# A block-diagonal causal convolution that reads its input in place, with its weights spread to 128 columns, inverse square roots as powers on GpSimd, and a new order of work

### What does this kernel compute?

```python
hn = rmsnorm(h, norm_mix_g)
za, zg, zu, zv = jnp.split(hn @ w_in + b_in, [512, 1024, 1536], axis=-1)
a = za * jax.nn.sigmoid(zg)                       # GLU, 512 channels
a = causal_depthwise_conv(a, conv_w, conv_b)      # 31 taps, per channel
conv_out = jax.nn.silu(layernorm(a, conv_ln_g, conv_ln_b))
u = jax.nn.gelu(zu)
v = layernorm(jax.nn.gelu(zv), gm_ln_g, gm_ln_b)
gm_out = u * (causal 128x128 mixing of v per head and chunk, plus b_s)
h = h + jnp.concatenate([conv_out, gm_out], axis=-1) @ w_out
h = h + cross_attention(rmsnorm(h, norm_xa_g), rmsnorm(mem, mem_norm_g), ...)
h = h + swiglu(rmsnorm(h, norm_ffn_g), w_gate_up, w_down)
return rmsnorm(h, final_norm_g)
```

### Which lines change?

The copies (`windows`) go. The Toeplitz weights of a channel group become 128 wide and block-diagonal, spread from the compact form by four masks (`expand` on VectorE, `spread` on ScalarE) instead of two, and two matmuls that accumulate read `aTT` directly, once one block earlier and once in place. The first channel group is convolved before the last GLU product, the others between v, u and the next v. The inverse roots of rows 8 to 15, of the halo and of v's LayerNorm become an addition and a power of -0.5 on GpSimd, and the squares of rows 8 to 11 stand between the first sigmoids. The GLU transposes keep their code. The loads of Toeplitz blocks 2 and 3 and of the second half of `w_uv` move in GpSimd's order.

```diff
-    k.tbd_t = [tile("tbd%d" % i, at, [128, 32, 2, 64], BF16) for i, at in enumerate((R4, R4 + 8 * KB, R6))]
+    k.tbd_t = [tile("tbd%d" % i, at, [128, 32, 2, 128], BF16) for i, at in enumerate((R4 + 16 * KB, R4, R2))]
     k.tbd_t.append(k.tbd_t[0])
-    k.win = [tile("win%d" % i, at, [128, 2, 2, 64, 32], BF16) for i, at in enumerate((R4 + 16 * KB, R2))]
...
-    k.ytmp = [tile("ytmp%d" % i, R6 + 10 * KB + 2 * KB * i, [128, 512], F32) for i in range(2)]
+    k.ytmp = [tile("ytmp%d" % i, (R6 + 6 * KB if i < 2 else R4 - 4 * KB) + 2 * KB * i, [128, 512], F32) for i in range(4)]
...
-def windows(eng, k, g, part):
-    def block_before(c, n, lo, hi, sem):
-        eng.dma_start(out=k.win[c // 2][0:64, c % 2:c % 2 + n, g, lo:hi, :],
-                      in_=k.aTT[64 * g:64 * g + 64, c:c + n, lo:hi, :]).then_inc(sem, 16)
...
-    windows(sp, k, 0, "third")
-    windows(sp, k, 0, "last")
...
+    def inverse_root(out, mean, eps, *key):
+        np_, n = out.shape[0], out.shape[1]
+        i = pool.tensor_scalar(out=k.safe_t[0:np_, 0:n], in0=mean, scalar1=eps, scalar2=None, op0=ALU.add)
+        i.then_inc(k.safe.sem, k.safe.hit(*key))
+        pool.wait_ge(k.safe.sem, k.safe.count(*key))
+        return pool.tensor_tensor(out=out, in0=k.safe_t[0:np_, 0:n], in1=k.power_t[0:np_, 0:n], op=ALU.pow)
+    def finish1(lo, hi):
+        pool.wait_ge(k.stat.sem, k.stat.count(0, hi - 1))
+        i = inverse_root(k.rstd_t[:, 0, lo:hi], k.stat_t[:, 0, lo:hi], RMS_EPS, "rows", hi)
+        i.then_inc(k.prstd.sem, k.prstd.hit(hi))
+        pool.wait_ge(k.prstd.sem, k.prstd.count(hi))
+    def rstd_v(t):
+        pool.wait_ge(k.mv.sem, k.mv.count(t, 3))
+        if t >= 2:
+            pool.wait_ge(k.vh.sem, k.vh.count(t - 2, 3))
+        i = inverse_root(k.rsv_t[t % 2][:], k.mv_t[t % 2][:, :, 1], LN_EPS, "v", t)
+        i.then_inc(k.rsv.sem, k.rsv.hit(t))
+        pool.wait_ge(k.rsv.sem, k.rsv.count(t))
...
-    pool.wait_ge(k.rstd.sem, k.rstd.count("halo"))
+    pool.wait_ge(k.power.sem, k.power.count())
+    finish1(8, 10)
+    finish1(10, 12)
+    pool.wait_ge(k.stat.sem, k.stat.count("halo"))
+    i = inverse_root(k.stath[0:32, 8:9], k.stath[0:32, 0:1], RMS_EPS, "halo")
+    i.then_inc(k.hrstd.sem, k.hrstd.hit())
+    pool.wait_ge(k.hrstd.sem, k.hrstd.count())
...
-    windows(pool, k, 1, "first")
-    pool.wait_ge(k.tbda.sem, k.tbda.count(0, 1))
-    pool.dma_start(out=k.tc[:, 0], in_=k.tz_d[:, 2]).then_inc(k.ld_tz[1], 16)
-    windows(pool, k, 1, "third")
-    pool.wait_ge(k.tbd.sem, k.tbd.count(1, 1))
-    pool.dma_start(out=k.tc[:, 1], in_=k.tz_d[:, 3]).then_inc(k.ld_tz[2], 16)
+    finish1(12, 14)
+    finish1(14, 16)
     for i in range(4):
         pool.wait_ge(k.tr_x[i], 16)
+    pool.wait_ge(k.tbda.sem, k.tbda.count(0, 1))
+    pool.wait_ge(k.tbd.sem, k.tbd.count(0, 3))
+    pool.dma_start(out=k.tc[:, 0], in_=k.tz_d[:, 2]).then_inc(k.ld_tz[1], 16)
     pool.dma_start(out=k.w_uv[:, 4:8, :], in_=w_in_v[:, 4:8, 1024:2048]).then_inc(k.ld_win["uv1"], 16)
-    windows(pool, k, 1, "last")
-    for j in range(4):
-        b, n = k.r1.find("C", 3, j)
-        pool.wait_ge(b.full, n + 1)
+    pool.wait_ge(k.tbda.sem, k.tbda.count(1, 1))
+    pool.wait_ge(k.tbd.sem, k.tbd.count(1, 3))
+    pool.dma_start(out=k.tc[:, 1], in_=k.tz_d[:, 3]).then_inc(k.ld_tz[2], 16)
+    rstd_v(0)
+    pool.wait_ge(k.y.sem, k.y.count(3, NT1 - 1))
...
+    rstd_v(1)
     mixed(0)
+    rstd_v(2)
     mixed(1)
...
+    rstd_v(3)
     conv_squares(2)
     mixed(2)
     conv_squares(3)
...
+    def conv(ch):
+        four = k.r1.take4("C", ch)
+        for b, n in four:
+            if n:
+                pe.wait_ge(b.out, n)
+        pe.wait_ge(k.tbda.sem, k.tbda.count(ch, 1 if ch < 2 else 0))
+        pe.wait_ge(k.tbd.sem, k.tbd.count(ch, 3))
+        pe.wait_ge(k.aT.sem, k.aT.count(NT1 - 1, ch))
+        for r in range(32):
+            b, n = four[r // 8]
+            for own in range(2):
+                i = pe.matmul(b.half[:, r * 64:(r + 1) * 64], lhsT=k.tbd_t[ch][:, r, own, :],
+                              rhs=k.aTT[:, ch, own:own + 64, r], start=(own == 0), stop=(own == 1))
+            if r % 8 == 7:
+                i.then_inc(b.full, 1)
...
+            if t == 3 and c == 3:
+                pe.wait_ge(k.aT.sem, k.aT.count("halo"))
+                conv(0)
...
-        for r in range(32):
-            b, n = four[r // 8]
-            for g in range(2):
-                i = pe.matmul(b.half[64 * g:64 * g + 64, r * 64:(r + 1) * 64], lhsT=k.tbd_t[ch][:, r, g, :],
-                              rhs=k.win[ch // 2][:, ch % 2, g, :, r], start=True, stop=True)
-            if r % 8 == 7:
-                i.then_inc(b.full, 1)
...
+    conv_made(0)
+    conv(1)
+    pe.wait_ge(k.ld_win["uv0"], 16)
+    pe.wait_ge(k.ld_win["uv1"], 16)
+    v(0)
+    conv_made(1)
     u(0)
+    conv(2)
+    conv(3)
+    conv_made(2)
     v(1)
+    conv_made(3)
     mix(0)
     u(1)
...
+        root = 1.0 / 32 if si == 0 and g >= 8 else 1.0
+        i = act.activation(out=junk[:], in_=k.h[:, g, :], func=AF.Square, scale=root, accum_out=k.stat_t[:, si, g:g + 1])
...
     for c in range(4):
         sigmoid(0, c)
-    for g in range(8, 12):
-        square1(g)
+        square1(8 + c)
     act.wait_ge(k.ld_xh, 16)
     act.wait_ge(k.stat.sem, k.stat.n)
-    i = act.activation(out=k.junk1[0:32, :], in_=k.xhalo[0:32, :], func=AF.Square, accum_out=k.stath[0:32, 0:1])
+    i = act.activation(out=k.junk1[0:32, :], in_=k.xhalo[0:32, :], func=AF.Square, scale=1.0 / 32, accum_out=k.stath[0:32, 0:1])
     i.then_inc(k.stat.sem, k.stat.hit("halo"))
-    finish(0, 8, 12)
-    finish_h(0, 1, "halo", 32)
...
-    finish(0, 12, 16)
+    def conv_rows(ch):
+        for t in range(NT1):
+            out(k.r1, "C", ch, t)
+            i = act.activation(out=k.yT[:, ch, 32 + 512 * t:32 + 512 * (t + 1)], in_=k.ytmp[ch // 2 * 2 + t % 2][:],
+                               func=AF.Identity, bias=bias(16 + ch))
+            i.then_inc(k.y.sem, k.y.hit(ch, t))
...
-                spread(2, c)
-    for ch in range(4):
-        for t in range(NT1):
-            out(k.r1, "C", ch, t)
-            i = act.activation(out=k.yT[:, ch, 32 + 512 * t:32 + 512 * (t + 1)], in_=k.ytmp[(4 * ch + t) % 2][:],
-                               func=AF.Identity, bias=bias(16 + ch))
-            i.then_inc(k.y.sem, k.y.hit(ch, t))
+                    act.wait_ge(k.hsx.sem, k.hsx.count("gained"))
+                spread(1, c)
...
-    def rstd_v(t):
-        act.wait_ge(k.mv.sem, k.mv.count(t, 3))
-        if t >= 2:
-            act.wait_ge(k.vh.sem, k.vh.count(t - 2, 3))
-        i = act.activation(out=k.lnv_t[t % 2][:], in_=k.mv_t[t % 2][:, :, 1], func=AF.Ln, bias=LN_EPS)
-        i.then_inc(k.lnv.sem, k.lnv.hit(t))
-        act.wait_ge(k.lnv.sem, k.lnv.count(t))
-        i = act.activation(out=k.rsv_t[t % 2][:], in_=k.lnv_t[t % 2][:], func=AF.Exp, scale=-0.5)
-        i.then_inc(k.rsv.sem, k.rsv.hit(t))
...
+    b, n = k.r1.find("glu", NT1 - 1, "a", 3)
+    act.wait_ge(b.full, n + 1)
+    act.wait_ge(k.ld_tz[1], 16)
+    spread(2, 0)
+    conv_rows(1)
+    act.wait_ge(k.ld_tz[2], 16)
+    spread(3, 0)
     gelu_v(0)
-    rstd_v(0)
     gelu_u(0)
+    conv_rows(2)
+    conv_rows(3)
     gelu_v(1)
-    rstd_v(1)
     gelu_u(1)
...
+    def expand(ch, lo):
+        for m in range(lo, 4):
+            if m > lo:
                 dve.wait_ge(k.tbd.sem, k.tbd.count(ch, m - 1))
             i = dve.tensor_scalar(out=k.tbd_t[ch][:, :, :, 32 * m:32 * m + 32], in0=k.tc[:, ch % 2, :, :, :],
                                   scalar1=k.vec[:, 37 + m:38 + m], scalar2=None, op0=ALU.mult)
             i.then_inc(k.tbd.sem, k.tbd.hit(ch, m))
+    def conv_rows(ch):
+        for t in range(NT1):
+            if t == 0:
+                for j in range(4):
+                    full(k.r1, "C", ch, j)
+            if t >= 2:
+                dve.wait_ge(k.y.sem, k.y.count(ch, t - 2))
+            elif ch % 2:
+                dve.wait_ge(k.y.sem, k.y.count(ch - 1, t + 2))
+            b, n = k.r1.find("C", ch, t)
+            i = dve.transpose(out=k.ytmp[ch // 2 * 2 + t % 2][:].rearrange("p (b t) -> p b t", t=32),
+                              in_=b.half[:].rearrange("p (r b) -> p b r", b=64)[:, 16 * t:16 * t + 16, :])
+            i.then_inc(b.out, 1)
...
+            if t == 3 and c == 3:
+                conv_rows(0)
...
-                expand(1)
+                expand(0, 2)
             if t == 2 and c == 2:
                 halo_glu()
+            if t == 3 and c == 0:
+                dve.wait_ge(k.hsx.sem, k.hsx.count("gained"))
+                expand(1, 2)
...
+    dve.wait_ge(k.ld_tz[1], 16)
+    expand(2, 1)
+    conv_rows(1)
     dve.wait_ge(k.ld_bv, 16)
     v_rows(0)
+    dve.wait_ge(k.ld_tz[2], 16)
+    expand(3, 1)
     v_normal(0)
+    conv_rows(2)
+    conv_rows(3)
     v_rows(1)
     mixed(0)
     v_normal(1)
...
```

(108 more changed lines are left out.)

### Where does the old version spend its time?

The page is one execution under the profiler, slowest core; times in us unless marked ns, Lnnn a source line. Parts: engine busy times, 40 slices in busy tenths (PEclk is TensorE's granted clock), DMA queues, the critical chain, the costliest instruction groups (busy, mean ns, idle before and its releaser), DMA issues.

```text
span 848.4 us, 12720 instructions; the slowest of 8 cores (840.2 to 848.4 us)
## 1 busy us (share of the span) xinstructions
PE 809.8 (95%) x4248; PEld 388.0 (46%) x4248; DVE 439.5 (52%) x676; ACT 300.5 (35%) x582; POOL 85.2 (10%) x102
## 2 busy tenths in 40 slices
PE   3887999999999999999999999999999999999996
PEld 2443564444466444434444444444444444444443
DVE  4577376788746766766533332333323323325447
ACT  3465366577963444442111111111111111134544
POOL 5031242562000000000100000000010000000000
PEclk9989899999999999999999999999999999999999
DMA  8998653009793799459780009400095000002114
GB/s 184 282 197 130 143 104 59 1 11 187 138 173 40 113 128 139 79 116 149 114 136 0 2 0 136 89 1 1 0 132 92 1 1 1 0 2 100 50 75 173
DMA packets 82431, 73.79 MB, mean 87 GB/s; under 512 B 56832, under 2 KB 65680, under 8 KB 82240
## 3 DMA queue, kind: packets, MB, share of 16 engines
q0 software_dynamic: 21360, 41.36, 29.9%
q1 hardware_dynamic: 61008, 31.62, 16.9%
HBM read 81.09 MB, written 8.39 MB: 105 GB/s over the span
## 4 chain that ended last, share of the span: by engine, by line
PE 87%; DMA 4%; issue 3%; DVE 3%; ACT 2%; POOL 0%; SPq 0%; DVEq 0%; ACTq 0%; POOLq 0%
PE psB L618 41%; PE psA L618 40%; DMA sb_h<-x 2%; DMA sb_hnT<-sb_hs1w 1%; PE psA L669 1%; PE psA L869 1%; PE psB L869 1%; DMA sb_win<-sb_aTT 1%; ACT sb_junk L991 1%; DVE sb_hs1w L1368 1%; PE psA L766 0%; PE psB L766 0%; PE psA L896 0%; PE psB L669 0%; PE psB L630 0%
## 5 line engine op out<-in xcount | busy, mean ns | idle before, releaser
L1580 DVE TENSOR_TENSOR sb_h<-psB,sb_h 128x512 f32<-128x512 f32 x111 | 75.6, 689 | 63.9 <-PE psB L618 63.9
L991 ACT ACTIVATE sb_junk<-sb_h 128x1024 bf16<-128x1024 f32 x63 | 66.5, 1055 | 74.1 <-DVE sb_h L1580 53.6
L1713 DVE TENSOR_TENSOR sb_hmid<-psA,sb_sg 128x512 bf16<-128x512 f32 x45 | 31.1, 691 | 114.8 <-PE psA L618 105.1
L1265 ACT ACTIVATE sb_sg<-psB 128x512 f32<-128x512 f32 x44 | 26.3, 597 | 175.2 <-PE psB L618 171.2
L1265 ACT ACTIVATE sb_sg<-psA 128x512 f32<-128x512 f32 x44 | 26.2, 597 | 169.5 <-PE psA L618 169.4
L618 PE MATMUL psB<-sb_wd,sb_hmid 128*128 128x512 bf16 x358 | 85.4, 379 | 0.0
L618 PE MATMUL psA<-sb_hnT,sb_wg 128*128 128x512 bf16 x352 | 83.1, 379 | 2.0 <-DMA sb_hnT<-sb_hs 2.0
L618 PE MATMUL psA<-sb_hnT,sb_wu 128*128 128x512 bf16 x360 | 85.0, 379 | 0.0
L618 PE MATMUL psA<-sb_wd,sb_hmid 128*128 128x512 bf16 x346 | 82.8, 379 | 1.4 <-DVE sb_hmid L1713 1.4
L1713 DVE TENSOR_TENSOR sb_hmid<-psB,sb_sg 128x512 bf16<-128x512 f32 x43 | 29.7, 691 | 104.4 <-PE psB L618 101.2
L618 PE MATMUL psB<-sb_hnT,sb_wg 128*128 128x512 bf16 x352 | 83.2, 379 | 0.0
(11 more groups left out here) (200 smaller groups left out, 965.9 us busy)
## 6 DMA issues: line engine op xcount, KB each, us to landing
out<-sb_yb SPq DMA_DIRECT2D x15, 512.0 KB, 2.7
sb_h<-x SPq DMA_DIRECT2D x8, 512.0 KB, 12.1
sb_h<-x POOLq DMA_DIRECT2D x8, 512.0 KB, 34.7
sb_wg<-ffn_w_gate_up POOLq DMA_DIRECT2D x2, 1536.0 KB, 15.5
sb_wu<-ffn_w_gate_up POOLq DMA_DIRECT2D x2, 1536.0 KB, 24.4
sb_wd<-ffn_w_down POOLq DMA_DIRECT2D x2, 1536.0 KB, 31.2
sb_w_glu<-w_in POOLq DMA_DIRECT2D x4, 512.0 KB, 20.9
sb_w_uv<-w_in POOLq DMA_DIRECT2D x2, 1024.0 KB, 16.3
```

The source lines that it names most:

```text
L991: i = act.activation(out=junk[:], in_=k.h[:, g, :], func=AF.Square, accum_out=k.stat_t[:, si, g:g + 1])
L1265: act.activation(out=k.sgb[m % 2][:], in_=b.f32(), func=AF.Silu).then_inc(b.out, 1)
L1580: i = dve.tensor_tensor(out=k.h[:, g, hf * 512:(hf + 1) * 512], in0=b.f32(), in1=k.h[:, g, hf * 512:(hf + 1) * 512], op=ALU.add)
L1713: dve.tensor_tensor(out=k.hmid[i % 2][:, c, :], in0=b.f32(), in1=k.sgb[m % 2][:], op=ALU.mult).then_inc(b.out, 1)
```

### How fast was the old version?

| what | value |
| --- | --- |
| time, median of 3 runs (lowest, highest) | 847.19 us (847.0, 847.77) |
| span of the profiled execution, its slowest core (the eight: 840.2 to 848.4) | 848.4 us |
| TensorE busy, weight loads busy | 809.8 us (95%), 388.0 us |
| VectorE, ScalarE, GpSimd busy | 439.5, 300.5, 85.2 us |
| TensorE idle 0 to 60 us, 60 to 180 us, 180 to 848 us | 20.4, 5.7, 12.5 us |
| granted clock 50 to 60 us, 80 to 90 us | 0.74 and 0.58, 0.81 and 0.51 (5 us each) |
| spread of one Toeplitz block column, VectorE / ScalarE | 0.74 us (x4) / 1.99 us (x4) |
| table load of ScalarE | 1.28 us |

### What was predicted before the run?

TensorE, busy 95% of the span, was taken to bound the kernel, its lack nearly all in the first 120 us. 847.2 - 7.0 - 4 - 1.9 + 2 = 836 us, range 828 to 845.

### What happened to the run time?

The edit cost 2.3% of the run time.

The kernel after took 867.3 us (the median; 865.93 to 868.49, four runs), the one before 847.48 us as the median of its runs beside it. The ratio is 1.0227, with a 95% interval of 1.0208 to 1.0247. The prediction was 836 us. The profiled execution took 868.49 us, with a span of 866.8 us on its slowest core, against 848.4 us before.

A forecast was written before the change was run, and what follows sets the result against it.

The forecast's parts named there:

- the input's stride stays, so I leave the 59 ns: Convolution: 256 matmuls of 64 columns stay at about 59 ns, 15.1 us, although their weights become 128 wide.
- the better case: Convolution: matmuls at the 28 ns of the halo's 128-wide ones would take off 8 us; not counted in the forecast.
- other products now fill the gaps: Convolution: about 1 us of lower clock goes because TensorE has other work between the matmuls.
- a transposing DMA that lands late: Rows 12 to 15, before tile 3: transfer takes 3.3 instead of 11.5 us, TensorE's wait and slow products go: 7.0 us off.
- powers in pairs of rows: Rows 8 to 11: powers on GpSimd start earlier and need no table; up to 5.6 us lie there, 4 counted.
- The allowance of 2 us for new waits: Added 2 us for new waits on VectorE and ScalarE, which gain spreads of the weights, and on GpSimd.
- what could make the kernel slower: Near 168 to 181 us: GpSimd's powers and the spreads delay moments, normalisation and mixing, clock drops: 852 us, chance of slower 0.06.
- 1.9 off: Convolution: its waits, 0.9 us, and about 1 us of lower clock go.

### Why was the prediction wrong?

**The main cause.** The change feeds the convolution from the GLU tile with one element in every 64 bytes, behind weights 128 columns wide, and such a matmul of 64 columns takes 110 to 113 ns instead of 59. On the slowest core (core 7 before, core 5 after) the four convolutions grew from 15.72 to 28.26 us, and the products behind them lost another 5.3 us at a lower granted clock. With the same matmuls reading neighbouring elements they took 29 ns each, the products behind the first ones ran at full clock, and the kernel took 847.42 us instead of 867.3.

**The step that failed: "the input's stride stays, so I leave the 59 ns".** The stride had stayed, but the width of the weights had not, and the two act together. With the wide weight and neighbouring elements a matmul took 29 ns. With the stride and a weight of 64 columns, from the same tile, it took 55 to 58 ns (3.50 to 3.70 us for 64), and in the kernel before 59. With the stride and 128 columns it took 110 ns, with accumulation or without. The prediction read two prices off the old trace, 59 ns (strided, 64 wide) and 28 ns (neighbouring elements, 128 wide, the halo's matmuls of 32 columns). It took the new combination at the first, with the second as the better case; it lay above both. Why the width doubles the strided price was not settled. That the old matmuls ran side by side on the two output halves is no explanation as it stands: with eight in a row into the same half they took 60 to 67 ns.

The Trainium skill, in "Advanced Engine Details and Errata", section "SBUF Cachelines", says that SBUF has lines of 16 bytes and that at least two hits on a line are needed to absorb the latency of its memory. The trace agrees in direction: every element of the strided read lies in a line of its own, and behind the same wide weight it takes 110 ns against 29.

**The step on the clock.** The prediction counted about 1 us of regained clock in the convolution, since "other products now fill the gaps". The gaps were filled, TensorE counting as busy all through the four convolutions, and the granted clock fell all the same: it was 0.79 in the first convolution and 0.50, half speed (1.2 GHz), all through the fourth. In the runs with neighbouring elements or half the width it stayed at 1.00 in the stretches read there.

**The early stage: right in size, but on the slowest cores only.** The prediction took off 7.0 us for a transposing DMA that lands late and the slow products behind it, and 4 us for powers in pairs of rows. On the slowest core the four transposing DMAs now land in 3.1 to 3.3 us, and the wait of 4.61 us before tile 3 and the slow products behind it are gone. Two things changed there, the copies and the order of the loads, and no run separates them. TensorE begins tile 3 at about 75.67 us (73.94 plus eight products of 216 ns), when it used to begin waiting at 80.36 (84.97 - 4.61): 4.7 us earlier. By the fourth channel group the lead is 11.75 us, so 7.05 more. That these meet the 4 and the 7.0 is in part luck. In the kernel before only cores 1 and 7 waited so long for that DMA, 5.39 and 4.61 us; of the six others two did not wait at all and four waited 0.48 to 1.43 us, and they reached the fourth channel group at 90.40 to 92.72 us, not at 98.22. After the change the eight cores reach it at 83.84 to 86.47, so on those six the lead is 3.9 to 8.3 us, core by core. One of them, core 2, had a span of 846.1 us before: so 7.0 us off the two slowest cores could by itself take only some 2 us off the kernel's time.

**The allowance of 2 us for new waits was too small.** TensorE's waits for the mixing, with the half-clock stretches behind them, cost 4.3 + 3.1 + 2.1 = 9.5 us on the slowest core. The last two, 5.2 us, come from where one power stands in GpSimd's queue: it waits for v's moments, and squares that could have run in that time follow it. With the squares put ahead of that power the wait fell from 4.89 to 1.81 us, the products behind it ran at full clock, and the kernel took 860.4 us. For the first wait no run isolates the cause; it was 2.78 us in the kernel after (1.19 to 2.78 us on its eight cores) and still 3.4 us with the fast convolution, so it is not the slow matmuls. In the trace GpSimd's squares, 8.02 us, and a power stand ahead of the mixing there, and GpSimd had waited for the convolution's rows until 141 us, as the last two convolutions come behind u. The prediction had named such waits, with drops of the clock, as what could make the kernel slower, at 852 us; alone they are too small for 867.

**The sum, term by term.** The prediction's terms (7.0, 4 and 1.9 off, 2 on) are a gain of 10.9 us; the spans of the slowest cores, 848.4 us before and 866.8 after, show a loss of 18.4. Of these 29.3 us, 14.4 are the convolution (12.5 us longer where 1.9 shorter was forecast), 5.3 the products behind it, 7.5 the waits and 2.8 what is left, less 0.75 by which the early lead was larger than forecast. Even at the old price of a strided matmul the forecast would have been missed: with half the weight width (and half of each sum left out), at 55 to 58 ns, the two cores whose clock stayed up had spans of 846.5 and 847.0 us, not some 11 us under the 848.4 of before.

**What is left.** With neighbouring elements, and so a fast convolution, the kernel only came back to the old time. The core read there was 14.27 us ahead at the fourth channel group (98.22 - 83.95), and its convolutions took 7.8 us instead of 15.7 with waits: together some 22 us. The waits before the output projection took back 11.3 (0.5 + 2.0 + 2.4 + 3.4 + 4.9 = 13.2 us against 1.8 before) and the low clock behind two of them 3.6; its span was 3.4 us shorter than before. Some 3 us of the rest, and 2.3 of the 2.8 us in the kernel after, lie behind the first 16 matmuls of the output projection and are not explained; the eight cores of the kernel before differ by 8.2 us among themselves.

### What carries over to other kernels?

The price of a strided matmul holds only for the weight width it was measured with: before a copy is dropped and the weights are widened for it, measure the new matmul by itself, with its own stride and its own width. Moving the stride to the writer is no way out by itself: the transposes that wrote with a stride of 130 bytes cost VectorE 28 us more, and the kernel took 869.65 us, no less than with the strided reads. When a loss stands on the slowest core alone, removing it gains only the distance to the next core: look at the other cores in the same stage before counting it. When a small operation moves to another engine, ask what stands behind it in that engine's queue while it waits.

### What did the runs show of the hardware that was not expected?

- The strided convolution at full width does not follow the array's clock: 7.07 us for 64 matmuls at a granted clock of 0.91 and 7.07 us at 0.50.
- The granted clock fell to half without any idle time of TensorE on the page: it was 0.91 in the third convolution and 0.50 in the fourth, both counted as busy throughout. After the first convolution 16 products took 5.53 us instead of 3.62.
- A power on GpSimd is cheap: 0.72 us for 128x2, 1.03 to 1.52 us for 128x4 and 1.39 us for 32x1, and 0.2 to 1.1 us for the addition before it.
- A 128x512 bf16 transpose on VectorE takes 0.71 us with contiguous writes and 2.47 us with a stride of 130 bytes.
